# Position bias of the block compression on TensorE, and the output products ordered by head group

**Profiler page.** How to read it: one execution, slowest core, us unless ns; L and a number is a source line. 1 busy time by engine, 2 the same in 40 slices (tenths; PEclk the granted TensorE clock), 3 DMA queues, 4 the chain that set the end, 5 groups by cost and what they waited for, 6 DMA issues and landing times. The chain is left out here.

```text
span 4440.4 us, 89587 instructions
## 1 busy us (share of the span) xinstructions
PE 4011.7 (90%) x36954; PEld 3662.9 (82%) x36954; DVE 2229.3 (50%) x4939; ACT 1179.7 (27%) x2557; POOL 1779.3 (40%) x2332
## 2 busy tenths in 40 slices
PE   8887899988789999999999778999787999999997
PEld 8876788875559999999898677888655699999996
DVE  5577444337854532524456764443477544234153
ACT  2154223325562000000212532332255510000001
POOL 5521312215765443444354321211266644444342
PEclk9998899988999999999999888999889999999998
DMA  3343422221004122131323343322200131221312
GB/s 113 97 128 103 146 66 76 78 75 37 13 11 134 43 73 100 43 110 60 101 85 101 117 161 85 84 72 72 91 6 11 35 118 43 89 83 44 124 43 86
DMA packets 203690, 350.43 MB, mean 79 GB/s; under 512 B 73123, under 2 KB 137123, under 8 KB 202403
## 3 DMA queue, kind: packets, MB, share of 16 engines
q1 hardware_dynamic: 203282, 344.70, 24.8%
HBM read 253.44 MB, written 95.90 MB: 79 GB/s over the span
## 5 line engine op out<-in xcount | busy, mean ns | idle before, releaser
L2530 POOL CAST wr_hi<-wr_raw 128x256 fp32r<-128x256 f32 x584 | 261.3, 447 | 907.2 <-PE ps L2565 901.3
L2532 POOL TENSOR_TENSOR wr_lo<-wr_raw,wr_hi 128x256 fp32r<-128x256 f32 x584 | 550.0, 942 | 46.7
L2565 PE MATMUL ps<-xh,wr_hi 128*128 128x384 f32 x2064 | 453.5, 328 | 0.0
L2565 PE MATMUL ps<-xh,wr_lo 128*128 128x384 f32 x2064 | 453.1, 327 | 0.0
L2565 PE MATMUL ps<-xl,wr_hi 128*128 128x384 f32 x2064 | 453.1, 327 | 0.0
L1314 POOL TENSOR_TENSOR rc_CT<-rc_AT,rc_masks 128x256 f32<-128x256 f32 x192 | 137.9, 738 | 660.4 <-DVE rc_AT L1349 482.1
L2565 PEld LDWEIGHTS ps<-xh,wr_hi 128*128 128x128 f32 x2064 | 349.2, 188 | 0.3
L2565 PEld LDWEIGHTS ps<-xh,wr_lo 128*128 128x128 f32 x2064 | 348.8, 188 | 0.0
L2565 PEld LDWEIGHTS ps<-xl,wr_hi 128*128 128x128 f32 x2064 | 348.8, 188 | 0.0
L2603 ACT ACTIVATE de_c<-de_c 128x1088 f32<-128x1088 f32 (+1 forms) x44 | 49.1, 1116 | 1097.8 <-DVE de_c L2690 1097.8
L2565 PE MATMUL ps<-de_mixh,wr_hi 128*128 128x384 f32 (+3 forms) x1440 | 322.1, 332 | 7.9 <-DVE de_mixl L2637 7.9
(11 more groups left out here) (431 smaller groups left out, 8494.0 us busy)
## 6 DMA issues: line engine op xcount, KB each, us to landing
sa_kvp<-in_cache SPq DMA_DIRECT2D x128, 256.0 KB
scr_xres<-de_x SPq DMA_DIRECT2D x56, 544.0 KB, 2.7
de_x<-scr_xres SPq DMA_DIRECT2D x56, 544.0 KB, 3.6
wr_raw<-in_w_gate SPq DMA_DIRECT2D x42, 512.0 KB, 3.5
wr_raw<-in_w_up SPq DMA_DIRECT2D x42, 512.0 KB, 3.5
rc_arbk<-scr_arbk SPq DMA_DIRECT2D x32, 512.0 KB, 4.7
wr_raw<-in_w_down SPq DMA_DIRECT2D x32, 512.0 KB, 3.7
pr_raw<-in_w_rw SPq DMA_DIRECT2D x28, 512.0 KB, 4.5
```

Source lines behind the costliest of these rows:

```text
L2530: pool.tensor_copy(hi[:, k, :], raw[:, k, :]).then_inc(w_hi, 1)
L2532: pool.tensor_tensor(lo[:, k, :], raw[:, k, :], f32(hi[:, k, :]), ALU.subtract).then_inc(w_ready, 1)
L2565: m = pe.matmul(ps[:, (bank + b) * BANK:(bank + b) * BANK + cols], w[rows, k, :], x[rows, k, o:o + cols], start=(k == 0 and i == 0), stop= ...
```

**Starting point.**

| | before |
|---|---|
| median of three runs | 4442.18 us (4436.2 to 4443.98) |
| the profiled execution's own time | 4442.18 us |
| its span | 4440.4 us |
| mean granted clock of TensorE | 0.948 of full speed |
| TensorE busy, matmul / weight load | 4011.7 us (90%) / 3662.9 us (82%) |
| VectorE, GpSimd, ScalarE busy | 2229.3 (50%), 1779.3 (40%), 1179.7 us (27%) |

**Computes.**

```python
def compress_blocks(rows, pe, w1, w2):          # 32-row blocks, stride 16
    ...
    blocks = jnp.take(rows, idx, axis=1) + pe[:, None, :]
    flat = blocks.transpose(0, 1, 3, 2, 4).reshape(b, n_cmp, NSA_KV_HEADS, CMP_BLOCK * HEAD_DIM)
    return jax.nn.silu(flat @ w1) @ w2
...
        o_s = jnp.einsum('bqgrk,bqgkd->bqgrd', p_s.astype(dt), gath[..., 1, :])   # selected
...
        o_w = jnp.einsum('bqgrk,bkgd->bqgrd', p_w.astype(dt), win[:, :, 1])       # window
```

**Modification.** Two things change in the stage, once per layer and once per sequence. The bias: VectorE's 32 weighing instructions and the four products with ones go; TensorE instead forms `pe @ w1` directly, as 64 products of a 128x128 block of `w1` with one column of `pe`, 16 accumulated for each of four columns, in four steps of 16 products. VectorE waits for all four. The outputs of the selected and window branches: the products of the two head groups alternated, block by block; now all those of group 0 come first, then those of group 1.

```diff
         def sample_tensor(pe):
             pe.wait_ge(e_s_added, 4)
-            for n in range(3):
-                yield
-            pe.wait_ge(weighed, 32)
+            pe.wait_ge(w1_in, 96)
             for n in range(4):
-                m = pe.matmul(ps[:, BD + n:BD + n + 1], wsum[:, n * P:(n + 1) * P], cst["ones"][:, 0:1], start=True, stop=True)
-            m.then_inc(bias_done, 1)
-            yield
+                for q in range(16):
+                    m = pe.matmul(ps[:, BD + n:BD + n + 1], w1[:, n // 2, q, (n % 2) * P:(n % 2 + 1) * P],
+                                  pe_[:, n // 2, q:q + 1], start=(q == 0), stop=(q == 15))
+                m.then_inc(bias_done, 1)
+                yield
...
-                oo = [ps[32 * g:32 * g + 32, BC + 256:BC + 320] for g in range(2)]
-                for n in range(2):
-                    for g in range(2):
-                        pe.matmul(oo[g], pwT[:, n, 32 * g:32 * g + 32], wk[:, n, P + g * HD:P + (g + 1) * HD], start=(n == 0), stop=False)
                 for g in range(2):
-                    m = pe.matmul(oo[g], pwT[0:8, 2, 32 * g:32 * g + 32], wn[:, P + g * HD:P + (g + 1) * HD], start=False, stop=True)
+                    oo = ps[32 * g:32 * g + 32, BC + 256:BC + 320]
+                    for n in range(2):
+                        pe.matmul(oo, pwT[:, n, 32 * g:32 * g + 32], wk[:, n, P + g * HD:P + (g + 1) * HD], start=(n == 0), stop=False)
+                    m = pe.matmul(oo, pwT[0:8, 2, 32 * g:32 * g + 32], wn[:, P + g * HD:P + (g + 1) * HD], start=False, stop=True)
                 m.then_inc(w_out, 1)
...
-                oo = [ps[32 * g:32 * g + 32, BD:BD + 64] for g in range(2)]
-                for n in range(8):
-                    e, pp = n // 4, n % 4
-                    for g in range(2):
-                        pe.matmul(oo[g], pT[:, n, 32 * g:32 * g + 32], kvp[:, pp, e * 512 + 384 + g * HD:e * 512 + 384 + (g + 1) * HD], start=(n == 0), stop=False)
                 for g in range(2):
-                    m = pe.matmul(oo[g], pT[0:8, 8, 32 * g:32 * g + 32], kn[:, P + g * HD:P + (g + 1) * HD], start=False, stop=True)
+                    oo = ps[32 * g:32 * g + 32, BD:BD + 64]
+                    for n in range(8):
+                        e, pp = n // 4, n % 4
+                        pe.matmul(oo, pT[:, n, 32 * g:32 * g + 32], kvp[:, pp, e * 512 + 384 + g * HD:e * 512 + 384 + (g + 1) * HD], start=(n == 0), stop=False)
+                    m = pe.matmul(oo, pT[0:8, 8, 32 * g:32 * g + 32], kn[:, P + g * HD:P + (g + 1) * HD], start=False, stop=True)
                 m.then_inc(s_out, 1)
...
-            dve.wait_ge(w1_in, 96)
-            for q in range(16):
-                for kv in range(2):
-                    acc, row = wsum[:, 256 * kv:256 * kv + 256], w1[:, kv, q, :]
-                    if q == 0:
-                        dve.tensor_scalar(acc, row, pe_[:, kv, q:q + 1], None, ALU.mult).then_inc(weighed, 1)
-                    else:
-                        dve.wait_ge(weighed, 2 * q + kv - 1)
-                        dve.scalar_tensor_tensor(out=acc, in0=row, scalar=pe_[:, kv, q:q + 1], in1=acc, op0=ALU.mult, op1=ALU.add).then_inc(weighed, 1)
-                if q % 5 == 4:
-                    yield
-            dve.wait_ge(bias_done, 1)
+            for n in range(3):
+                yield
+            dve.wait_ge(bias_done, 4)
             dve.tensor_copy(bias[:, :], ps[:, BD:BD + 4]).then_inc(bias_kept, 1)
```

More of the change, by code:

```diff
@@ L838, in scan_with_samples @@
                   "u_top u_bottom st_done s_added s_ready out_done out_copied rows_kept y_kept state_kept")
-    sample_names = ("row_in0 row_in1 sorted q_sorted cm_in gates_in prepared weighed bias_done bias_kept k_turned k_even k_odd hidden hid_ready sel_turned "
+    sample_names = ("row_in0 row_in1 sorted q_sorted cm_in gates_in prepared bias_done bias_kept k_turned k_even k_odd hidden hid_ready sel_turned "
                     "win_turned c_made kc_kept ks_kept kw_kept c_scored w_scored s_scored c_maxed c_exp c_ready imp_ready w_masked "
@@ L854, in scan_with_samples @@
          u_top, u_bottom, st_done, s_added, s_ready, out_done, out_copied, rows_kept, y_kept, state_kept) = scan_sems
-        (row_in0, row_in1, sorted_, q_sorted, cm_in, gates_in, prepared, weighed, bias_done, bias_kept, k_turned, k_even, k_odd, hidden, hid_ready, sel_turned,
+        (row_in0, row_in1, sorted_, q_sorted, cm_in, gates_in, prepared, bias_done, bias_kept, k_turned, k_even, k_odd, hidden, hid_ready, sel_turned,
          win_turned, c_made, kc_kept, ks_kept, kw_kept, c_scored, w_scored, s_scored, c_maxed, c_exp, c_ready, imp_ready, w_masked,
@@ L908, in scan_with_samples @@
         pwT, pcT = pT[:, 0:3, :], pT[0:64, 3, :]
-        wsum = pT[:, 0:8, :].rearrange("p n t -> p (n t)")
         pg = sc.sb("sa_pg", [64, 72])
@@ L1410, in sample_tensor @@
             pe.wait_ge(e_s_added, 4)
-            for n in range(3):
-                yield
-            pe.wait_ge(weighed, 32)
-            for n in range(4):
-                m = pe.matmul(ps[:, BD + n:BD + n + 1], wsum[:, n * P:(n + 1) * P], cst["ones"][:, 0:1], start=True, stop=True)
-            m.then_inc(bias_done, 1)
-            yield
+            pe.wait_ge(w1_in, 96)
+            for n in range(4):
+                for q in range(16):
+                    m = pe.matmul(ps[:, BD + n:BD + n + 1], w1[:, n // 2, q, (n % 2) * P:(n % 2 + 1) * P],
+                                  pe_[:, n // 2, q:q + 1], start=(q == 0), stop=(q == 15))
+                m.then_inc(bias_done, 1)
+                yield
             for c in range(NB + 1):
@@ L1428, in sample_tensor @@
                     else:
-                        pe.wait_ge(w1_in, 96)
                         pe.wait_ge(bias_kept, 1)
```

**Predicted.** TensorE was taken to bound the stage, its steps being in fixed order. Bias 10 us plus output order 10 us made 20 us, from 4442 to 4462 us; predicted 4461 us, range 4444 to 4475 us.

**Effect.** The edit cost 0.78% of the run time.

| | before | after |
|---|---|---|
| median | 4441.1 us (5 runs, 4436.2 to 4443.98) | 4473.35 us (5 runs, 4466.69 to 4482.94) |
| ratio, 95% interval | | 1.0078 [1.0066, 1.0090] |
| span of the profiled execution | 4440.4 us | 4476.4 us |
| mean granted clock | 0.948 | 0.946 |
| TensorE busy, matmul / weight load | 4011.7 / 3662.9 us | 4088.9 / 3734.7 us |

The kernel is 0.78% slower, about 35 us (0.0078 x 4441.1; 32 us between the two medians). VectorE lost 25 us of work and TensorE gained 77 us.

What follows compares the result with a forecast made beforehand.

Steps and rivals of the forecast that it cites:

- That nothing is won by taking away VectorE's chain: Bias: warm, 14 us of products against 11.92 + 1.87 = 13.8 us; nothing won, as sorted rows arrive no earlier.
- The clock under the new bias: New bias, 128 instructions: 14 us warm, 28 us cold (10 us per layer lost); half taken, 5 us per layer.
- The price of an alternating product: Outputs on TensorE: alternating groups start an instruction every 0.036 us.
- The price of a grouped product: Outputs: products staying in one half take 0.054 us; 0.58 us more for 32 instructions, 9 us in 16 sequences.
- The window's products: Window branch outputs: their grouping brings the cost of the order from 9 us to 10 us.
- The order as a whole: Outputs of selected and window branches: grouping costs 10 us on TensorE, nearly all on the path.
- Why grouping costs: Outputs: neighbouring products that stay in one half of the output don't overlap; 0.054 against 0.036 us an instruction.
- The rival that would have ended faster: Bias, outputs: products under 0.11 us, TensorE warm, grouped overlap kept; samples gain 5 us per layer, 4432 us; faster 0.06.

**Why the prediction had the direction right and the size too small.**

The cause of the slowdown is TensorE's time in the stage of scan and samples, in two parts that nearly add up to it: with the bias alone on TensorE the kernel took 17 us more (ratio 1.0039), with the outputs alone in grouped order 22 us more (1.0049); both together 35 us (1.0078). The forecast was 19 us, from some 10 for each part: two terms of its sum were too small, the clock lost under the new bias and the price of the grouped order.

- **That nothing is won by taking away VectorE's chain: right.** TensorE's idle 12 us in each layer were filled with 64 products of its own, and the rows of the first sequence arrive no earlier. The best case of the idea was run: with the 64 products kept at full clock they took 14.7 us, TensorE still waited 4.42 and 6.05 us for the sorted rows, and the time was that of before (ratio 1.0005 [0.9996, 1.0015]).
- **The clock under the new bias: right in kind, too mild.** The prediction priced the 128 instructions at 14 us at full clock and 28 us at half, which would lose 0 or 10 us per layer, and took half, 5 us. The two prices, 0.11 and 0.217 us an instruction, held: with the bias alone 46 of them took 5.30 us at full clock, 0.115 us each, and in the change 32 took 6.92 us at half, 0.216 us each. In the trace of the change the clock was 1.00 for the first microseconds, then 0.50 to the end; the 128 instructions took 25.3 us and the samples began 8.6 and 8.5 us later, 17 us in all instead of 10. There was no ground for the middle: the granted clock of 0.73 was that of a stretch in which TensorE mostly stood idle (busy 7.69 of 20 us), and told nothing of how it would run under these products. With 64 columns in each product in place of one, the clock stayed at 1.00 and the loss was gone (ratio 1.0005), so it was the single column that cost the clock.
- **The price of an alternating product: read from a slow row.** The prediction took 0.036 us an instruction from a row that the records put partly at a lower clock. The kernel before shows it, in its timeline a sequence later and in busy time by stretch (granted clock third from the end; the first stretch is that of the row it took):

```profile
2871.01 1.09 PE L1527 MATMUL ps<-sa_kvp,sa_pT 128*32 128x64 f32 x32
2872.02 0.30 PE L1529 MATMUL ps<-sa_kn,sa_pT 8*32 8x64 f32 x4
```

```profile
2818.00:2819.50 1.50, 1.50 (x41) 1.29 (x38) 0.69 (x1) 0.00 (x0) 0.00 (x0) 0.81 0.00 0
2871.00:2872.20 1.20, 1.20 (x40) 1.06 (x36) 0.00 (x0) 0.40 (x2) 1.12 (x2) 1.00 0.13 32
```

  At full clock it is 1.01 / 32 = 0.032 us.
- **The price of a grouped product: borrowed from another shape.** 0.054 us came from products with 64x64 weights. With 128x32 weights it is 1.01 / 16 = 0.063 us, twice the alternating price and not 1.5 times. For the selected branch that is 1.23 us a sequence (2847.24 to 2848.47 is the second group, which ran beside the first before) instead of 0.58 us.
- **The window's products: nearly left out.** They were given 1 us in all. They took 0.58 us a sequence before and 1.14 us in groups, so 9 us over 16 sequences. Only little of this is hidden: TensorE's waits for ScalarE's exponentials were 35.0 us before and 33.3 us with the order alone, 1.7 us less.
- **The order as a whole** was therefore 22 us instead of 10. The grouped products grew by 1.8 us a sequence and the run with the order alone lost 1.4 us a sequence. Over its two layers TensorE was busy 29.6 us more and idle 7.4 us less: beside those 1.7 us, its waits for VectorE's results in the steps of the scan fell by 4.4 us (12.0 to 7.6) and those for ScalarE's by 1.0 us (1.6 to 0.6).
- **Why grouping costs: right, now borne out by a run.** The prediction said that neighbours in the same part of the output don't overlap. The two head groups write different output rows (0 to 31 and 32 to 63), and neighbours that do so run in each other's time. With the alternation kept but both groups' selected products written to the same rows of two banks, which leaves the selected branch out of group 1's result, 32 instructions took 1.91 us instead of 1.01 us and the kernel 23 us more (ratio 1.0052). So the cost doesn't need repeated adding to one place; whether changing banks costs anything by itself was not tested. The Trainium skill's page "TensorE: Matmul & The Clock Gate", in Part 3 under "Measured speedup vs the span model", has three products of 32 output rows and 512 columns, packed side by side, gain 2.38 times. The gain of 2.0 times for two products of 64 columns here (0.063 over 0.032) is of the same kind.

The rival that would have ended faster asked for single-column products quicker than 0.11 us, a clock that stays up, and grouped products that still overlap. None of the three held: at full clock 46 instructions took 5.30 us, 0.115 us each, the clock fell to 0.50, and a grouped product took 0.063 us. Even with the clock kept up by 64 columns, the first turn of the keys waited for the sorted rows.

**What to carry to other kernels.**

Work that an idle engine could take over is worth only what the next wait leaves: here the rows came no earlier, so the best possible outcome was no change. Price an instruction from rows of its own shape, and read the granted clock of just that stretch with it; a merged row at a mixed clock misprices it. Order small products so that neighbours write different output rows: here 32 instructions took 1.0 us in that order and 2.0 us without.

**What the hardware showed that was not expected.**

- TensorE's clock fell while it was busy without a gap, under products with one column: it was busy 1.00 of 1.00 us in the microsecond in which the clock fell (0.83), and 5.00 of 5.00 us later at a granted clock of 0.50. With 64 columns, the same 128 weight loads ran at 1.00 and the bias took 14.7 instead of 22.8 us. More columns were cheaper. The Trainium skill's page "TensorE: Matmul & The Clock Gate" says in Part 1 that the gate goes by how busy the engine has been. Here it fell though the records show no idle time, and the measurement decides.
- At full clock an instruction with 128x128 float32 weights took the same time with one column as with 64: 46 in 5.30 us and 44 in 5.12 us, 0.115 and 0.116 us each. The columns were free there. The two rows, of the bias alone with one column and with 64, in the same window of their timelines:

```profile
489.91 5.30 PE L1413 MATMUL ps<-cp_pe,cp_w 128*128 128x1 f32 x46
```

```profile
490.04 5.12 PE L1413 MATMUL ps<-cp_pe,cp_w 128*128 128x64 f32 x44
```

- The overlap of neighbours holds although each of them multiplies over all 128 partitions. The Trainium skill's page "TensorE: Matmul & The Clock Gate" says in Part 3, under "What overlaps and what doesn't", that a weight load overlaps with running products only when their row groups, strips of the array's rows, differ. Here both neighbours used all of them and only the output rows differed, and two instructions, each with its weight load, ran in the time of one (0.032 against 0.063 us each); the measurement decides.
